# Output projection, norm and feed-forward of a layer as one block by chunks of 344 tokens

### Which function is being tuned?

```python
D_MODEL = 1024
D_FF = 2816
def forward(x, ...):
    for l in range(2):
        xn = rmsnorm(x, W['norm_mix'][l])
        ...                                     # mixer of layer l gives o
        mix = o @ W['w_out'][l]
        x = x + mix
        h = rmsnorm(x, W['norm_ffn'][l])
        gu = h @ W['ffn_w13'][l]
        x = x + (silu(gu[..., :D_FF]) * gu[..., D_FF:]) @ W['ffn_w2'][l]
    return rmsnorm(x, W['norm_final'])
```

### What was edited?

One function, `back_half`, takes the place of `add_projection` and `ffn`, and works through chunks of 344 tokens. All output weights are split once and stay on chip, in the room that hidden tiles take later. The projection goes chunk by chunk instead of tile by tile. The feed-forward takes three chunks instead of two halves, one matmul of 344 columns instead of two of 258, and its weights pass through two raw buffers and a ring of four split ones; the second matrix comes in three parts per output tile (8, 8 and 6 of 22 hidden tiles). Squares are taken and added slice by slice, as each slice of the stream gets its final sum, and roots and reciprocals chunk by chunk, both for the norm within and for the norm after. Tokens of the next chunk are split while the second matmuls of the present one run. The copy of the stream to memory goes out by chunks. The norms of layer 1 and of the end no longer call `norm_roots`.

```diff
-def norm(nc, m, gi, d=None, keep=None):
...
+def norm(nc, m, gi, d=None):
+
+    RSTD = m.RSTD[:]
...
+    if d is not None:
+        norm_roots(nc, m, carve(m.AR, 0, (2, TOK)), RSTD, d)
...
-def add_projection(nc, m, label, w):
...
-def ffn(nc, m, gi, w13, w2):
...
+PARTS = ((0, 8), (8, 16), (16, FT))
+NP2 = len(PARTS)
+
+
+def back_half(nc, m, label, gi, w_out, w13, w2, keep=None):
...
+    RING = 4
+    T1, T2 = 2 * FT, NP2 * KT
+    HEAD = ONE + RING
+    GROUPS = CHUNKS
...
+        WH, WL = over("WH", [P, RING, KT * P], m.at_ot), over("WL", [P, RING, KT * P], m.at_ot + 4 * RING * KT * P)
+        TH, TL = sb("TH", [P, 2, KT, CH], F32R), sb("TL", [P, 2, KT, CH], F32R)
...
+        HH, HL = over("HH", [P, FT, CH], at_h), over("HL", [P, FT, CH], at_h + 4 * FT * CH)
+        OWH, OWL = over("OWH", [P, KT, KT * P], at_h), over("OWL", [P, KT, KT * P], at_h + 4 * KT * KT * P)
         RAW = sb("RAW", [P, 2, KT * P], F32)
+        SIL, TMP = sb("SIL", [P, 2, CH], F32), sb("TMP", [P, 2, CH], F32)
+        SQ = sb("SQ", [P, 2, CH], F32)
...
+            def load(n, i, per, src):
+                sp.wait_ge(wl_ready, i * per + n - 1 + HEAD)
+                sp.dma_start(RAW[:, n % 2, 0:src.shape[-1]], src).then_inc(raw_in[n % 2], 16)
+
+            def put_aside(g):
+                sp.wait_ge(added, (g + 1) * KT + HEAD)
+                sp.dma_start(keep[:, :, GROUPS[g][1]], m.XT[:, :, GROUPS[g][1]]).then_inc(m.x_moved, 16)
+
+            for n in range(KT):
+                load(n, 0, 0, w_out[n])
+            for g in range(3):
+                with sp.Fori(0, T1 // RING) as i:
+                    for u in range(RING):
+                        load(loaded(tile0(g, 0)) + u, i, RING, w13[ds(i * RING + u, 1)].rearrange("n p c -> p (n c)"))
+                if g >= 1 and keep is not None:
+                    put_aside(g - 1)
+                with sp.Fori(0, 2) as i:
+                    for u in range(T2 // 2):
+                        a, b = PARTS[u % NP2]
+                        load(loaded(tile0(g, 1)) + u, i, T2 // 2,
+                             w2[ds(i * (KT // 2) + u // NP2, 1), :, a * P:b * P].rearrange("n p c -> p (n c)"))
+            if keep is not None:
+                put_aside(2)
+                sp.wait_ge(m.x_moved, m.moves * 16)
...
+            def project(c, n):
+                idx = c * KT + n
+                if c == 0:
+                    pe.wait_ge(wl_ready, n + 1 + HEAD)
+                pe.wait_ge(ol_ready, c + 1 + ONE)
+                pe.wait_ge(o_added, max(idx - 1, 0) + ONE)
+                for k in range(KT):
+                    for p, (wgt, tok) in enumerate(((OWH, TH), (OWH, TL), (OWL, TH))):
+                        mm = pe.matmul(m.PS[:, 4 + idx % 2, 0:CH], wgt[:, n, k * P:(k + 1) * P], tok[:, c % 2, k],
+                                       start=(k + p == 0), stop=(k == KT - 1 and p == 2))
+                mm.then_inc(o_done, 1)
+
+            def square_sum(j):
+                pe.wait_ge(sq_added, (j + 1) * KT + ONE)
+                pe.matmul(m.PS[:, 6 + j % 2, 0:CH], m.ones[:], RSTD[:, GROUPS[j % 3][1]], start=True, stop=True)\
+                  .then_inc(ss_ready, 1)
+
+            def passes(t, i, per, bank, kt, hi, lo, k0=0, last=True):
+
+                pe.wait_ge(wl_ready, i * per + loaded(t) + 1 + HEAD)
+                for k in range(kt):
+                    w = slice(k * P, (k + 1) * P)
+                    for n, (wgt, tok) in enumerate(((WH, hi), (WH, lo), (WL, hi))):
+                        mm = pe.matmul(m.PS[:, bank, 0:CH], wgt[:, t % RING, w], tok[:, k0 + k],
+                                       start=(k0 + k + n == 0), stop=(last and n == 2 and k == kt - 1))
+                mm.then_inc(w_used, 1)
+
+            for c in range(3):
+                for n in range(KT):
+                    project(c, n)
+                    if c >= 1 and n == 1:
+                        square_sum(c - 1)
+            for g in range(3):
+                b = (g + 1) % 2
+                pe.wait_ge(xl_ready, (g + 1) * KT + ONE)
+                with pe.Fori(0, FT // 2) as i:
+                    for v in range(2):
+                        f = g * FT + v
+                        pe.wait_ge(silu_ready, i * 2 + f - 1 + HEAD)
+                        passes(tile0(g, 0) + 2 * v, i, RING, 2 * v, KT, TH[:, b], TL[:, b])
+                        pe.wait_ge(h_ready, i * 2 + f - 1 + HEAD)
+                        passes(tile0(g, 0) + 2 * v + 1, i, RING, 2 * v + 1, KT, TH[:, b], TL[:, b])
+                square_sum(2 + g)
+                with pe.Fori(0, 2) as i:
+                    for u in range(KT // 2):
+                        pe.wait_ge(added, i * (KT // 2) + g * KT + u - 1 + HEAD)
+                        for p, (k0, k1) in enumerate(PARTS):
+                            pe.wait_ge(hl_ready, g * FT + k1 + HEAD)
+                            passes(tile0(g, 1) + u * NP2 + p, i, T2 // 2, 4 + u % 2, k1 - k0, HH, HL, k0, p == NP2 - 1)
+            square_sum(5)
...
+            def square(q):
+                c, n = q // KT % 3, q % KT
+                if q < 3 * KT:
+                    act.wait_ge(o_added, q + 1 + ONE)
+                else:
+                    act.wait_ge(added, q - 3 * KT + 1 + HEAD)
+                act.wait_ge(sq_added, max(q - 1, 0) + ONE)
+                act.activation(SQ[:, q % 2], m.XT[:, n, GROUPS[c][1]], ACT.Square).then_inc(sq_ready, 1)
...
+            def upper(t, i=0, per=0, kt=KT):
+
+                n = loaded(t)
+                act.wait_ge(raw_in[n % 2], i * (per // 2 * 16) + (n // 2 + 1) * 16 + ONE)
+                act.wait_ge(w_used, i * per + t - RING + 1 + HEAD)
+                act.activation(WH[:, t % RING, 0:kt * P], RAW[:, n % 2, 0:kt * P], ACT.Copy).then_inc(wh_ready, 1)
...
+                with act.Fori(0, FT // 2 - 1) as i:
+                    for v in range(2):
+                        gate(g, i, v)
+                        for u in range(2):
+                            upper(tile0(g, 0) + RING + 2 * v + u, i, RING)
+                        hidden(g, i, v)
+                for v in range(2):
+                    gate(g, FT // 2 - 1, v)
+                    for u in range(2):
+                        upper_second(g, 2 * v + u)
+                    hidden(g, FT // 2 - 1, v)
+                root(2 + g)
+                for n in range(KT):
+                    if g < 2:
+                        upper_token(g + 1, n)
+                    for u in range(NP2 * n + RING, NP2 * n + RING + NP2):
+                        if u < T2:
+                            upper_second(g, u)
+                        elif g < 2:
+                            upper(tile0(g, 1) + u)
+                    square((3 + g) * KT + n)
+            root(5)
...
+            def token(g, k):
+                if k == 0:
+                    dve.wait_ge(rstd_ready, g + 1 + ONE)
+                    if g == 0:
+                        dve.wait_ge(o_done, 2 * KT + ONE)
+                    else:
+                        dve.wait_ge(w_used, tile0(g - 1, 1) + HEAD)
+                        dve.wait_ge(hl_ready, g * FT + HEAD)
+                if k < KT:
+                    if g * KT + k >= 2:
+                        dve.wait_ge(xl_ready, g * KT + k - 1 + ONE)
+                    dve.scalar_tensor_tensor(out=(TMP, SIL)[k % 2][:, 0], in0=m.XT[:, k, GROUPS[g][1]],
+                                             scalar=m.gains[:, gi, k:k + 1], in1=RSTD[:, GROUPS[g][1]],
+                                             op0=ALU.mult, op1=ALU.mult).then_inc(x_ready, 1)
+                if k >= 1:
+                    dve.wait_ge(xh_ready, g * KT + k + ONE)
+                    dve.tensor_tensor(TL[:, (g + 1) % 2, k - 1], (TMP, SIL)[(k - 1) % 2][:, 0],
+                                      TH[:, (g + 1) % 2, k - 1].bitcast(F32), ALU.subtract).then_inc(xl_ready, 1)
...
+                with dve.Fori(0, FT // 2) as i:
                     for v in range(2):
+                        f = g * FT + v
+                        dve.wait_ge(w_used, i * RING + tile0(g, 0) + 2 * v + 2 + HEAD)
+                        dve.wait_ge(silu_ready, i * 2 + f + 1 + HEAD)
+                        dve.wait_ge(hl_ready, i * 2 + f - 1 + HEAD)
+                        dve.tensor_tensor(TMP[:, v], m.PS[:, 2 * v + 1, 0:CH], SIL[:, v], ALU.mult).then_inc(h_ready, 1)
+                        dve.wait_ge(hh_ready, i * 2 + f + 1 + ONE)
+                        h = (slice(None), ds(i * 2 + v, 1))
+                        dve.tensor_tensor(HL[h], TMP[:, v:v + 1], HH[h].bitcast(F32), ALU.subtract).then_inc(hl_ready, 1)
+                invert(2 + g)
+                for n in range(KT):
+                    if g < 2:
+                        token(g + 1, n)
+                    add_second(g, n)
+                    if n >= 1:
+                        add_square((3 + g) * KT + n - 1)
+                if g < 2:
+                    token(g + 1, KT)
+                add_square((3 + g) * KT + KT - 1)
+            invert(5)
...
```

(214 more changed lines are left out.)

175 lines of the change are left out of this document (removed).

### What did one profiled run look like?

One profiled execution on the slowest core, in us unless ns is written; L12 is line 12 of the kernel. 1 busy time (PEld: TensorE's weight loads), 2 busy tenths in 40 slices (PEclk: granted clock), 3 DMA queues, 4 the chain that ended last, 5 costly groups with the idle time before them and its releaser, 6 DMA issues. The chain is left out here.

```text
span 4381.3 us, 69699 instructions
## 1 busy us (share of the span) xinstructions
PE 3642.1 (83%) x25455; PEld 3362.0 (77%) x25455; DVE 1246.3 (28%) x2012; ACT 1104.5 (25%) x1915; POOL 1250.2 (29%) x876
## 2 busy tenths in 40 slices
PE   5988887991688886789999994887887869999996
PEld 5966666991477775789999994775775769999996
DVE  3044430001043335233213203324234242302312
ACT  2144440000022222134312212222222134312221
POOL 2300002433032222134334431322332124344432
PEclk8888886995599887899999997988988879999998
DMA  1400004872000011022222321010011112222322
GB/s 68 131 1 0 0 29 151 269 228 63 22 20 27 29 44 44 29 81 91 88 85 92 93 86 64 25 48 28 25 45 55 38 57 91 89 89 86 92 89 78
DMA packets 130978, 303.75 MB, mean 69 GB/s; under 512 B 19690, under 2 KB 72234, under 8 KB 129020
## 3 DMA queue, kind: packets, MB, share of 16 engines
q1 hardware_dynamic: 89660, 241.75, 17.3%
q10 hardware_dynamic: 29440, 32.78, 2.3%
q0 software_dynamic: 11776, 27.80, 1.9%
HBM read 283.56 MB, written 22.89 MB: 70 GB/s over the span
## 5 line engine op out<-in xcount | busy, mean ns | idle before, releaser
L544 POOL TENSOR_TENSOR ffn_WL<-ffn_RAW,ffn_WH 128x1024 fp32r<-128x1024 f32 (+1 forms) x240 | 627.2, 2614 | 1036.1 <-ACT ffn_WH L602 1036.1
L562 PE MATMUL PS<-ffn_XH,ffn_WH 128*128 128x258 f32 x2816 | 796.3, 283 | 58.5 <-DVE ffn_XL L654 56.5
L562 PE MATMUL PS<-ffn_XL,ffn_WH 128*128 128x258 f32 x2816 | 797.6, 283 | 0.0
L562 PE MATMUL PS<-ffn_XH,ffn_WL 128*128 128x258 f32 x2816 | 797.6, 283 | 0.0
L562 PEld LDWEIGHTS PS<-ffn_XH,ffn_WH 128*128 128x128 f32 x2816 | 534.0, 190 | 60.9 <-issue 60.9
L562 PEld LDWEIGHTS PS<-ffn_XL,ffn_WH 128*128 128x128 f32 x2816 | 534.7, 190 | 0.0
L562 PEld LDWEIGHTS PS<-ffn_XH,ffn_WL 128*128 128x128 f32 x2816 | 533.0, 189 | 0.0
L223 PE MATMUL PS<-layer_XH,layer_WH 128*128 128x344 f32 x1248 | 409.3, 328 | 93.4 <-POOL layer_WL L208 89.4
L602 ACT ACTIVATE ffn_WH<-ffn_RAW 128x1024 fp32r<-128x1024 f32 (+1 forms) x240 | 274.4, 1143 | 799.8 <-PE PS L562 775.0
L562 PE MATMUL PS<-ffn_HH,ffn_WH 128*128 128x258 f32 x1408 | 402.7, 286 | 22.6 <-DVE ffn_HL L672 22.6
L223 PE MATMUL PS<-XL,layer_WH 128*128 128x344 f32 x1248 | 406.4, 326 | 0.0
(11 more groups left out here) (351 smaller groups left out, 5828.9 us busy)
## 6 DMA issues: line engine op xcount, KB each, us to landing
ffn_RAW<-in_w SPq DMA_DIRECT2D x176, 512.0 KB, 3.6
ffn_RAW<-in_w SPq DMA_DIRECT2D x64, 704.0 KB, 4.0
layer_AR<-in_cmp SPq DMA_DIRECT2D x192, 128.0 KB, 4.2
layer_AR<-in_cmp POOLq DMA_DIRECT2D x192, 128.0 KB, 4.1
layer_AR<-in_cmp ACTq DMA_DIRECT2D x128, 128.0 KB, 4.0
layer_WR<-in_w_even SPq DMA_DIRECT2D x54, 256.0 KB, 2.6
layer_WR<-in_w_odd SPq DMA_DIRECT2D x50, 256.0 KB, 2.6
XT<-in_xT SPq DMA_DIRECT2D x4, 1032.0 KB, 8.0
```

What stands on the lines that cost most here:

```text
L544: pool.tensor_tensor(lo, raw, hi.bitcast(F32), ALU.subtract).then_inc(wl_ready, 1)
L562: mm = pe.matmul(m.PS[:, f % 2 * 2 + c, 0:GC], wgt[:, t % 2, w], act[:, k0 + k, cols], start=(k0 + k + n == 0), stop=(n == 2 and k == kt - ...
```

### How fast was the old version?

| | before |
|---|---|
| time, median of 3 runs | 4380.21 us (4373.83 to 4380.98) |
| profiled execution: its time | 4383.11 us |
| profiled execution: span | 4381.3 us |
| TensorE (PE) busy | 3642.1 us, 83% |
| VectorE (DVE) busy | 1246.3 us, 28% |
| ScalarE (ACT) busy | 1104.5 us, 25% |
| GpSimd (POOL) busy | 1250.2 us, 29% |
| mean granted TensorE clock | 0.889 |

### Did it help?

Change in run time: -3.5%.

The kernel after takes 4225.81 us against 4379.95 us, a ratio of 0.9648 (95% interval 0.9635 to 0.9662): 154 us less. The forecast was 4190 us with a range of 4145 to 4255; the time lies in the range, 36 us above the likeliest value. The profiled execution has a span of 4225.5 us at a mean granted TensorE clock of 0.900 (before: 4381.3 and 0.889).

A forecast was written before the change was run, and what follows sets the result against it. TensorE was taken to set the pace, other engines counting only where it stands still. Standstills 178 us plus fewer matmuls 22 less 10 for weights gave 190 us saved: 4190 us, range 4145 to 4255.

The forecast's parts named there:

- The gap between projection and feed-forward: Between projection and feed-forward, 44.5 us almost without matmuls shrink to about 5 by summing in chunks: 40 us saved a layer.
- The wait for the second half's tokens: In the feed-forward, a 28 us wait placed in the middle of the second matmuls: 26 us saved a layer.
- The wait for the last hidden tile: In the feed-forward, 11 us a layer of waiting for the last hidden rows, hidden by first parts: 10 us saved.
- The next norm's wait for its sum: After the feed-forward, the next norm's 13.5 us wait for its sum of squares, all counted as saved: 13 us a layer.
- A quarter fewer, wider matmuls: Feed-forward matmuls fall from 6,336 to 4,752 a layer, 766 against 755 us: 11 us saved a layer, 22 in all.
- 10 us were charged: Feed-forward weights are split three times, not twice; a tile every 3.7 us against 3.8 used: 10 us added in all.
- The forecast's 2.6: The 2.6 us term in the forecast's weight supply time per tile, (3.6 + 1.1 + 2.6)/2 = 3.7 us.
- The forecast's worst case: Loads land in 5 us, TensorE starves 0.6 us on each of 408 tiles, 245 us: about 4435 us; slower 0.04.

The follow-up runs named there:

- the second profile of the same kernel: The kernel after, unchanged, measured again on another chip beside the run with three things undone: 4227.56 us, ratio 0.9645 to the kernel before.

### Why the prediction held, and where its sum was wrong

The main cause of the 154 us is that the two norms of each layer were taken off TensorE's path. Before, TensorE stood still for about 45 us between projection and feed-forward while the stream was squared, summed, inverted and split into tokens, and for 49 and 44 us behind the feed-forward while the next norm did the same. After, the first gap is 2.9 us and the others are 33.2 and 28.3. With the squares held back until the projection was done, the gap was 35 us and the kernel 56 us slower than after; with the next norm summing for itself it was 23 us slower, although some 6 us of its longer standstills were the wait for a copy to memory; with both it was 82 us slower. These stretches shrank by 116 us in all, more than 82; 20 us of the difference stay because the chain, put back by chunks, takes 35 us a layer and not 45. With the second matmuls made to wait for all hidden tiles as well, 127 us were gone of 158, and all else together, the wider matmuls among it, was worth 31 us.

Point by point:

- The gap between projection and feed-forward was to shrink from 44.5 to 5 us, 40 a layer. It shrank by 41.9 and 42.6: right.
- "The wait for the second half's tokens, 28 us, falls in the middle of the second matmuls: 26 saved." This step failed, and it is the largest error: 52 us in all. The wait of 27.9 us ended at 1875.12 us, at the first matmul of the feed-forward, and was the second part of the very gap counted in the step before; the other was 12.9 us before the matmuls that sum the squares. It is not in the middle of the second matmuls: the kernel before already split its second half's tokens during those of the first half (2135 to 2147 us), and from 2264 us, where the second half began, to 2600 us TensorE waited for nothing but 5.6 us for a hidden tile and 1.0 us for PSUM to be emptied. Without the double count, the forecast's terms give 138 us.
- The wait for the last hidden tile, 11.3 us a layer, was to be hidden: it is gone, and short waits for tokens came instead, so TensorE's idle time in the feed-forward fell from 12.3 to 5.6 us. The early start on the first parts is worth more than these figures show, since there are now three changes of stage and not two: with it undone alone the kernel was 26 us slower.
- The next norm's wait for its sum, 13 us a layer, was sized too small: with roots and reciprocals 15.8 and 15.7 us went.
- A quarter fewer, wider matmuls were to save 11 us a layer. TensorE's busy time in the first layer's feed-forward fell from 766.5 us for 6,336 matmuls of 258 columns to 751.8 for 4,752 of 344: 14.7 us, 0.121 and 0.158 us each. Right in kind and nearly in size: the columns are the same, so only a small fixed part of each matmul is saved, about 9 ns as an estimate from these two figures.
- 10 us were charged because the supply of weights looked nearly level with their use, a tile every 3.7 us against 3.8. Nothing of it came: the loads landed in 3.3 us instead of 3.6, and GpSimd's split took 2.35 us a tile. The forecast's 2.6 was a mean that tiles of 1,408 columns had raised, and 2.35 is one that tiles of 768 lower; the median split took 2.40 us in both kernels. A tile can come every (3.3 + 1.03 + 2.35)/2 = 3.3 us, and no wait of a matmul for a weight is seen in the feed-forward. The forecast's worst case, 4435 us with loads landing in 5 us, is out.

So a double count of 52 us too much was met by 10 us of charge that did not fall due and some 6 us of terms that were sized too small: 190 - 52 + 10 + 6 = 154. The range held because it was wide enough for the error, not because the sum was right.

### What carries over to other kernels?

A reduction over the whole stream between two stretches of matmuls is on the path from end to end; taken slice by slice, as each slice becomes final, it runs behind the matmuls that make the next slices. How much is left depends on what the next matmuls need. The feed-forward begins with the first chunk, whose sum was complete while the last chunk was still projected: 2.9 of 45 us are left. The next norm takes the whole stream before its first matmul: the last slice's square, the last chunk's root and reciprocal and all the tokens stay on the path, 33.2 of 49 us. Before the waits of a table are added to idle stretches read elsewhere, each is put in its place in time: a wait whose start and end lie inside a gap already counted is the same time twice. Wider matmuls over the same columns are worth little (15 of 766 us for a quarter fewer) next to the standstills that a new order removes.

### What did the hardware show beside?

VectorE's subtraction of a hidden tile grew out of proportion: from 1,373 ns on 258 columns to 2,449 ns on 344, while VectorE adds two 344-column tiles of SBUF in 0.51 us where GpSimd is idle. The page's rows of the kernel before and of the kernel after:

```profile
L672 DVE TENSOR_TENSOR ffn_HL<-ffn_TMP,ffn_HH 128x258 f32 x176 | 234.8, 1373 | 83.8 <-ACT ffn_HH L622 83.8
...
L738 DVE TENSOR_TENSOR back_HL<-back_TMP,back_HH 128x344 f32 x132 | 323.2, 2449 | 124.1 <-ACT back_HH L604 124.1
```

The timelines of GpSimd and then of VectorE in the kernel after (start, duration, instruction, idle before it) show why:

```profile
1903.56 2.40 POOL L490 TENSOR_TENSOR back_WL<-back_RAW,back_WH 128x1024 fp32r<-128x1024 f32 x1 [0.36 <-ACT back_WH L591]
1909.03 4.77 POOL L490 TENSOR_TENSOR back_WL<-back_RAW,back_WH 128x1024 fp32r<-128x1024 f32 x2 [3.06 <-ACT back_WH L591]
```

```profile
1772.23 0.51 DVE L677 TENSOR_TENSOR RSTD<-RSTD,back_SQ 128x344 f32<-128x344 f32 x1
...
1904.03 2.30 DVE L738 TENSOR_TENSOR back_HL<-back_TMP,back_HH 128x344 f32 x1 [0.92 <-ACT back_HH L604]
...
1911.54 2.64 DVE L738 TENSOR_TENSOR back_HL<-back_TMP,back_HH 128x344 f32 x1 [0.88 <-ACT back_HH L604]
```

GpSimd's subtractions end at 1905.96 and 1913.80 us, VectorE's at 1906.33 and 1914.18: each time 0.37 or 0.38 us after GpSimd's, whatever its start. VectorE does not run slower throughout; it waits until GpSimd is done, and its own 0.5 us of work then ends a little later. The Trainium skill, "SBUF — State Buffer", section "SBUF: two separate sides", says that the two share a port pair as an exclusive lock held for the whole instruction, with a VectorE operation on two SBUF inputs among those that need it; this trace agrees, with 2.30 us against 0.51. No wait of TensorE shows it while TensorE works on other tiles. At a change of stage it does: where the second matmuls were made to wait for the last hidden tile, 2.2 us of the first wait of 3.6 us are such a subtraction. In the kernel after itself it stands in the wait for the last token of the second chunk (GpSimd, VectorE and TensorE):

```profile
2091.76 5.25 POOL L490 TENSOR_TENSOR back_WL<-back_RAW,back_WH 128x1024 fp32r<-128x1024 f32 x2 [2.16 <-ACT back_WH L591]
...
2092.13 2.67 DVE L700 TENSOR_TENSOR back_TL<-back_SIL,back_TH 128x344 fp32r<-128x344 f32 x1
...
2095.12 0.65 PE L529 MATMUL PS<-back_TH,back_WH 128*128 128x344 f32 x1 [3.89 <-DVE back_TL L700]
```

In the second profile of the same kernel GpSimd was idle at this point: the subtraction took 0.51 us, and TensorE waited 1.76 us instead of 3.89. So about 2 us of that wait are GpSimd's hold and not VectorE's work.
